# Head norms with a scale per token, a last output that comes out with tokens on partitions, and a second pass of the residual's products

## The diff under test

In the first mixer the division is left out of the head's output: the norm cancels a scale per token, so the epsilon is multiplied by the squared denominator instead (`bound` squared times `eps`, a product added to the sum of squares). Sums of squares are formed with tokens on partitions (one or two columns per block of 128 tokens), so roots and reciprocals are 128 x 8 and 128 x 4; ScalarE widens the reciprocals and TensorE turns them back by a product with the identity. The gated tile gets a second buffer and `gate_mixed` moves ahead of `norms`. The residual's products are run twice, the second pass starting the banks anew. The last feed-forward's output is formed with tokens on partitions, with the residual added by products with the identity; squares, roots and scales go block by block. The diff is cut; placements of tiles, names of semaphores and the waits of the stores are left out.

```diff
         r_f, r_i, r_e, r_sum = [place(f"row{n}", [T], at_a2 + (2 + n) * KB2) for n in range(4)]
-        ml_a, ml_b, gm_a, gm_b = [place(f"tile{n}", [T], at_a2 + (2 + n) * KB2) for n in range(4)]
+        ml_a, ml_b, gm_0, gm_b = [place(f"tile{n}", [T], at_a2 + (2 + n) * KB2) for n in range(4)]
+        gm_a = [gm_0, place("gm_1", [T], at_a + 15 * KB2)]
+        bound = place("bound", [T], at_a2 + 7 * KB2)
+        roots, over_root = [place(name, [3 * TB], at_a2 + 6 * KB2 + at) for name, at in (("roots", 512), ("over_root", 640))]
         g_col = place("g_col", [TB, H1], at_a2 + 6 * KB2)
...
                 if h:
-                    pe.wait_ge(gated_root, h)
+                    pe.wait_ge(gated_ready, h)
                 for b in range(TB):
...
                 if h:
-                    pe.wait_ge(h_root, h)
+                    pe.wait_ge(yg_ready, h)
+                    pe.wait_ge(ym_ready, h)
                 for j in range(TB):
...
+                def block(tile, b):
+                    return tile[:, b * P:b * P + P]
                 pe.wait_ge(gated_sq, h + 1)
-                nc.tensor.matmul(bank[7][:], cols(con, C_COLS, "blocks64"), gm_b[:], start=True, stop=True) \
-                    .then_inc(gated_ss, 1)
+                pe.wait_ge(den_ready, DEN_READY + h + 1)
+                for b in range(TB):
+                    mm = nc.tensor.matmul(bank[6][:, 2 * b:2 * b + 2], block(gm_b, b), cols(con, C_COLS, "blocks64")[:, 0:P:64],
+                                          start=True, stop=True)
+                mm.then_inc(gated_ss, 1)
                 if h + 1 < H1:
...
                 pe.wait_ge(h_sq, h + 1)
-                nc.tensor.matmul(bank[6][:], ones, ml_b[:], start=True, stop=True).then_inc(h_ss, 1)
+                for b in range(TB):
+                    nc.tensor.matmul(bank[5][:, b:b + 1], block(ml_b, b), ones[:, 0:1], start=True, stop=False)
+                    mm = nc.tensor.matmul(bank[5][:, b:b + 1], block(bound, b), eps, start=False, stop=True)
+                mm.then_inc(h_ss, 1)
+                pe.wait_ge(g_wide, G_WIDE + h + 1)
+                for b in range(TB):
+                    mm = nc.tensor.matmul(block(bank[6], b), block(gm_b, b), ident, start=True, stop=True)
+                mm.then_inc(g_spread, 1)
+                pe.wait_ge(h_wide, H_WIDE + h + 1)
+                for b in range(TB):
+                    mm = nc.tensor.matmul(block(bank[5], b), block(ml_b, b), ident, start=True, stop=True)
+                mm.then_inc(h_spread, 1)
...
             pe.wait_ge(y_lo_ready, 8)
-            pe.wait_ge(h_root, H1)
-            pe.wait_ge(gated_root, H1)
             for half in range(2):
...
-            for c in (0, 1, 2, 3, 4, 7, 5, 6):
-                if c == 5:
-                    pe.wait_ge(y_left, ROUNDS)
-                if c == 6:
-                    pe.wait_ge(y_right, ROUNDS)
-                for b in range(TB):
-                    nc.tensor.matmul(of_block(c, b), res[:, b, c * P:c * P + P], ident, start=b == 0, stop=False)
+            def residual_first(stop):
+                for c in (0, 1, 2, 3, 4, 7, 5, 6):
+                    if c == 5:
+                        pe.wait_ge(y_left, ROUNDS)
+                    if c == 6:
+                        pe.wait_ge(y_right, ROUNDS)
+                    for b in range(TB):
+                        nc.tensor.matmul(of_block(c, b), res[:, b, c * P:c * P + P], ident, start=b == 0,
+                                         stop=stop and b == TB - 1)
+            residual_first(True)
+            residual_first(False)
             for b in range(TB):
...
                             if q == per_half - 1 and d < 3:
+                                mm.then_inc(row_done, 1)
+                        mm.then_inc(unit_used, 1)
+            def last_rows(n0, n_chunks, ready, bank_free):
+                per_half = -(-n_chunks // 4)
+                lead = n_chunks - 4 * (per_half - 1)
+                for half in range(2):
+                    for q in range(per_half):
+                        n = n0 + half * per_half + q
+                        unit_wait(n)
+                        for b in range(TB):
+                            rows, tokens = bank[4 * half + b], slice(b * P, b * P + P)
+                            if q == 0:
+                                if half == 0:
+                                    bank_free(b)
+                                for c in range(4):
+                                    nc.tensor.matmul(rows[:, c * P:c * P + P], hs[:, 4 * half + c, tokens], ident,
+                                                     start=c == 0, stop=False)
+                            for k in range(4 if q else lead):
+                                c = lead + 4 * (q - 1) + k if q else k
+                                if half == 0 and b == 0:
+                                    ready(c)
+                                w = slice(k * 512, k * 512 + 512)
+                                mm = product(rows[:], hid2_hi[:, c, tokens], hid2_lo[:, c, tokens],
+                                             w_hi[:, n % 2, w], w_lo[:, n % 2, w], False, c == n_chunks - 1)
+                            if q == per_half - 1 and b < TB - 1:
                                 mm.then_inc(row_done, 1)
...
                     unit(u1 + j, base + FA + j)
+                if l == 1:
+                    last_rows(u1 + FC - FA, FC - FA, hidden_ready(FA), lambda b: pe.wait_ge(f_prod, base + FC - 1 + b // 2))
+                    return
                 out_rows(u1 + FC - FA, FC - FA, lambda c: (hid2_hi[:, c], hid2_lo[:, c]), hidden_ready(FA),
...
-            for half in range(2):
-                pe.wait_ge(h_added, 44 + 4 * half)
-                for b in range(TB):
-                    for c in range(4):
-                        mm = nc.tensor.transpose(bank[4 * half + b][:, c * P:c * P + P], hs[:, 4 * half + c, b * P:b * P + P],
-                                                 ident)
-                    mm.then_inc(fin_turned, 1)
...
                 if h:
-                    if h >= 2:
-                        act.wait_ge(y_lo_ready, 2 * h - 2)
                     act.wait_ge(num_ready, h)
-                    nc.scalar.activation(ml_a[:], bank[5][:], ACT.Abs).then_inc(nq_abs, 1)
+                    nc.scalar.activation(bound[:], bank[5][:], ACT.Abs).then_inc(nq_abs, 1)
                     act.wait_ge(gated_ready, h)
-                    nc.scalar.activation(gm_b[:], gm_a[:], ACT.Square).then_inc(gated_sq, 1)
+                    nc.scalar.activation(gm_b[:], gm_a[(h - 1) % 2][:], ACT.Square).then_inc(gated_sq, 1)
                 if h < H1:
...
                 if h:
+                    act.wait_ge(h_ready, h)
+                    nc.scalar.activation(ml_b[:], ml_a[:], ACT.Square)
+                    nc.scalar.activation(bound[:], bound[:], ACT.Square).then_inc(h_sq, 1)
                     act.wait_ge(gated_ss, h)
-                    nc.scalar.activation(gm_b[:], bank[7][:], ACT.Sqrt, scale=1.0 / 64, bias=eps).then_inc(gated_root, 1)
-                    act.wait_ge(h_ready, h)
-                    nc.scalar.activation(ml_b[:], ml_a[:], ACT.Square).then_inc(h_sq, 1)
+                    nc.scalar.activation(roots[:, 0:2 * TB], bank[6][:, 0:2 * TB], ACT.Sqrt, scale=1.0 / 64, bias=eps) \
+                        .then_inc(gated_root, 1)
                     act.wait_ge(h_ss, h)
-                    nc.scalar.activation(ml_b[:], bank[6][:], ACT.Sqrt, scale=1.0 / P, bias=eps).then_inc(h_root, 1)
+                    nc.scalar.activation(roots[:, 2 * TB:], bank[5][:, 0:TB], ACT.Sqrt, scale=1.0 / P).then_inc(h_root, 1)
+                    act.wait_ge(g_inverse, G_INVERSE + h)
+                    nc.scalar.activation(gm_b[:].rearrange("p (n c) -> p n c", c=64),
+                                         over_root[:, 0:2 * TB].unsqueeze(2).to_broadcast([P, 2 * TB, 64]), ACT.Copy) \
+                        .then_inc(g_wide, 1)
+                    act.wait_ge(h_inverse, H_INVERSE + h)
+                    nc.scalar.activation(ml_b[:].rearrange("p (b t) -> p b t", b=TB),
+                                         over_root[:, 2 * TB:].unsqueeze(2).to_broadcast([P, TB, P]), ACT.Copy) \
+                        .then_inc(h_wide, 1)
                     act.wait_ge(yg_ready, h)
-                    nc.scalar.activation(u_hi[:, 3 + h], gm_a[:], ACT.Copy).then_inc(yg_hi, 1)
+                    nc.scalar.activation(u_hi[:, 3 + h], gm_a[(h - 1) % 2][:], ACT.Copy).then_inc(yg_hi, 1)
                     act.wait_ge(ym_ready, h)
...
                     return
-                for n in range(u1 + FC - FA, u1 + FC - FA + 6):
-                    if n + 1 < N_UNITS:
-                        split(n + 1)
+                n0 = u1 + FC - FA
+                def row_square(half, b):
+                    if b < TB - 1:
+                        act.wait_ge(row_done, 30 + 3 * half + b + 1)
+                    else:
```

(97 more changed lines are left out.)

## What the kernel has to compute

```python
def head_rms(x):
    return x * lax.rsqrt(jnp.mean(x * x, axis=-1, keepdims=True) + EPS)

# mLSTM, per head: s = scores * decays
h = numer / jnp.maximum(jnp.abs(nq), jnp.exp(-m_t))[..., None]
h_m = jax.nn.sigmoid(o_pre) * h
y_m = head_rms(h_m) * g_mlstm_out              # 4 heads of 128
gated = u * mix
y_g = head_rms(gated) * g_gmlp_out             # 8 groups of 64
y = jnp.concatenate([y_m, y_g], axis=-1) @ w_out
...
h = h + hierarchical_moe(rms_norm(h, norm2_g))  # two experts per token
h = rms_norm(h, final_g)
...
# second block, layer 1
h = h + swiglu_ffn(rmsnorm(h, norm_ffn), ffn_w_in, ffn_w_down)
return rmsnorm(h, final_norm)
```

## Baseline

| what | us |
|---|---|
| median of three runs | 2344.38 |
| profiled execution | 2342.92, of it the span 2341.0 |
| TensorE busy | 2085.6 (89% of the span) |
| VectorE busy | 945.5 (40%) |
| ScalarE busy | 669.5 (29%) |
| chain: end of a head's sums to the next head's sums | 12.3 (227.64 to 239.93) |
| chain: end of the last head's sums to the output products | 15.7 (248.20 to 263.90) |
| chain: last product's end to the span's end | 18.3 (2322.67 to 2341.0) |
| store of one output block, issue to landing | 2.6 |

### One profiled run, no edit

One profiled execution on the slowest core, in us unless ns is written; L12 is line 12 of the kernel. 1 busy time (PEld: TensorE's weight loads), 2 busy tenths in 40 slices (PEclk: granted clock), 3 DMA queues, 4 the chain that ended last, 5 costly groups with the idle time before them and its releaser, 6 DMA issues.

```text
span 2341.0 us, 25524 instructions
## 1 busy us (share of the span) xinstructions
PE 2085.6 (89%) x10048; PEld 1523.4 (65%) x10048; DVE 945.5 (40%) x1144; ACT 669.5 (29%) x843; POOL 367.4 (16%) x354
## 2 busy tenths in 40 slices
PE   6997755787777778999989999999999999999997
PEld 5884542332223226888867888887788977888876
DVE  5428641000000004677765332334775434432333
ACT  3433220000000003566654221223222333221222
POOL 0000002000000000555541110111343101100100
PEclk9998777999999999999999999999999999999999
DMA  5220144999999995211112222223222322232220
GB/s 201 85 96 1 67 197 192 422 422 421 421 421 421 421 421 203 73 55 64 64 61 90 90 90 92 98 98 108 90 73 91 144 72 90 90 108 90 90 90 37
DMA packets 57639, 378.08 MB, mean 162 GB/s; under 512 B 8944, under 2 KB 9040, under 8 KB 13904
## 3 DMA queue, kind: packets, MB, share of 16 engines
q1 hardware_dynamic: 51120, 363.02, 39.6%
q0 software_dynamic: 6432, 13.83, 1.7%
HBM read 370.99 MB, written 15.26 MB: 165 GB/s over the span
## 4 chain that ended last, share of the span: by engine, by line
PE 63%; DMA 19%; DVE 9%; issue 5%; ACT 3%; POOL 1%; SPq 0%; DVEq 0%; POOLq 0%; ACTq 0%
PE bank L543 18%; PE bank L544 18%; PE bank L545 18%; DMA moe_w<-weights_in 17%; PE bank L762 3%; DVE o_tmp L2084 1%; DVE w_lo L1640 1%; POOL k_rot L2474 1%; PE bank L836 1%; PE bank L739 1%; DVE k_dec L2060 1%; PE bank L660 1%; DMA x_rows<-token_rows,slots 1%; PE bank L1129 1%; DVE tile L1757 1%
## 5 line engine op out<-in xcount | busy, mean ns | idle before, releaser
L543 PE MATMUL bank<-u_hi,w_hi 128*128 128x512 f32 x1216 | 488.6, 402 | 0.7 <-issue 0.7
L544 PE MATMUL bank<-u_lo,w_hi 128*128 128x512 f32 x1216 | 480.8, 395 | 0.0
L545 PE MATMUL bank<-u_hi,w_lo 128*128 128x512 f32 x1216 | 480.4, 395 | 0.0
L1640 DVE TENSOR_TENSOR w_lo<-raw,w_hi 128x2048 fp32r<-128x2048 f32 x96 | 231.7, 2413 | 285.7 <-ACT w_hi L1188 285.4
L739 PE MATMUL bank<-moe_w,xe 128*64 128x512 f32 x1088 | 259.3, 624 | 91.0 <-DMA moe_w<-weights_in 89.9
L543 PEld LDWEIGHTS bank<-u_hi,w_hi 128*128 128x128 f32 x1216 | 228.5, 188 | 57.2 <-issue 3.5
L544 PEld LDWEIGHTS bank<-u_lo,w_hi 128*128 128x128 f32 x1216 | 228.4, 188 | 55.6 <-issue 2.4
L545 PEld LDWEIGHTS bank<-u_hi,w_lo 128*128 128x128 f32 x1216 | 228.2, 188 | 55.8
L1188 ACT ACTIVATE w_hi<-raw 128x2048 fp32r<-128x2048 f32 x96 | 183.6, 1913 | 273.6 <-PE bank L545 272.7
L739 PEld LDWEIGHTS bank<-moe_w,xe 128*64 128x64 f32 x1088 | 90.5, 143 | 259.0 <-issue 258.8
L543 PE MATMUL bank<-w_hi,u_hi 128*128 128x256 f32 (+1 forms) x512 | 154.6, 302 | 12.5 <-DVE u_lo L1775 6.8
(11 more groups left out here) (406 smaller groups left out, 2752.5 us busy)
## 6 DMA issues: line engine op xcount, KB each, us to landing
moe_w<-weights_in SPq DMA_DIRECT2D x204, 1024.0 KB, 25.2
raw<-weights_in SPq DMA_DIRECT2D x128, 1024.0 KB, 4.8
y_pairs<-pair_rows SPq DMA_DIRECT2D x4, 1024.0 KB, 7.9
res<-x_in SPq DMA_DIRECT2D x1, 2048.0 KB, 7.9
token_rows<-xn POOLq DMA_DIRECT2D x1, 2048.0 KB, 8.7
v_rows<-vals SPq DMA_DIRECT2D x2, 1024.0 KB, 4.3
vals<-v_rows SPq DMA_DIRECT2D x2, 1024.0 KB, 6.9
out<-out_tile SPq DMA_DIRECT2D x4, 512.0 KB, 2.6
```

The source lines that it names most:

```text
L543: nc.tensor.matmul(out_ap, a_hi, b_hi, start=first, stop=False)
L544: nc.tensor.matmul(out_ap, a_hi, b_lo, start=False, stop=False)
L545: return nc.tensor.matmul(out_ap, a_lo, b_hi, start=False, stop=last)
L1640: nc.vector.tensor_tensor(w_lo[:, n % 2], raw[:, n % RAW], w_hi[:, n % 2].bitcast(F32), ALU.subtract) \
```

## On the chip

The edit hardly moved the run time (-0.32%).

The changed kernel takes 2336.78 us (median of six runs, 2333.53 to 2338.96) where the kernel before took 2344.49 us beside it. The ratio is 0.9968, with a 95% interval of 0.9958 to 0.9977: 7.5 us faster, 5.4 to 9.8. The profiled execution took 2336.96 us, with a span of 2335.0 us (2341.0 before).

What follows compares the result with a forecast made beforehand. It took nothing as limited by total work, each of three places having its own chain: mixer -5, residual 0, output -5, sum -10, set to -9 for missed waits. Predicted 2335.5 us, range 2327 to 2342.

Steps and rivals of the forecast that it cites:

- The output: After the last product: 18.3 us become about 6, -12.3; 32 residual products join TensorE's path, +7.4; net -5 us.
- The mixer's repeats: First mixer, three head repeats: VectorE's relief mostly becomes a new wait; -2 to +1.5 us each, likeliest -0.5.
- The rival that named a longer chain at the lower clock: First mixer: lengthened TensorE chain costs 5 us a head, spreads eat last head's gain; near 2352 us; slower 0.08.
- The last head's end: First mixer, 15.7 us from last head's sums to output products: loses two long reciprocals, shrinks by about 4 us.
- The mixer's terms: First mixer: three repeats at likeliest -0.5 us each and the last head's end at about -4, summed as -5 us.
- The second pass: Residual, ahead of the pair rows: overruns the 5.52 us wait by 1.9, may give back 2.0 by warm engine: 0.
- waits that no row named: Whole kernel: a little allowed for missed waits, turning the sum of -10 us into -9.

## Afterwards

### Why the prediction was right, and where it was off

The forecast was 2335.5 us and faster; measured were 2336.78 us and a ratio of 0.9968. What made the kernel faster is the new last output, 5.2 us alone (0.9978 to the kernel before), and then the new first mixer, 3.7 us alone (0.9984); the second pass of the residual's products gives nothing and probably takes some of it back. The three taken alone add up to 6.8 us (5.2 + 3.7 - 2.1) where 7.5 were measured.

- **The output, forecast -12.3 behind the last product and +7.4 ahead of it.** The end fell from 18.3 to 5.8 us, since one block's square, root and scaling are left instead of eight squares in a row and four blocks. The residual's products went on TensorE's path in full: with them left out that stretch took 369.0 us instead of 375.8. So -12.6 and +6.8. Nothing hides there because TensorE waits for nothing in the last feed-forward.
- **The mixer's repeats, forecast a likeliest -0.5 us each, with a longer wait and perhaps faster first products.** They fell from 20.42, 20.44 and 20.46 to 20.20, 20.04 and 19.83. VectorE's work in a head halved (19.9 to 9.6 us), and a reciprocal of 3.3 us put back at the end of each of three heads left the repeats behind it at 20.05 and 19.79: VectorE was relieved into waits. In two repeats the time from one head's sums to the next grew by 1.9 and 2.2 us, and the first products took 2.40 instead of 4.60, at a granted clock of 1.00 instead of 0.50; in the first repeat it grew by 0.6, and they took 4.09. The gain of a repeat is the small difference of the two and hangs on the clock: with the mixer's change alone the third repeat took 21.29 us, as its first products took 4.58 at a clock of 0.52. The rival that named a longer chain at the lower clock, 5 us a head, did not come.
- **The last head's end, forecast -4.** It fell from 15.8 to 12.8 us. Two reciprocals of 3.27 us and one of 3.36 left it; narrow products (one column wide), in part at the lower clock, a widening copy and the products that spread its result came in. The size was 1 us off. The mixer's terms came to -5.5, though -5 was put down for them; -4.3 was measured.
- **The second pass, forecast 0: the step that failed.** In its own place it did what was said, and a bit better: the pair products started 1.5 us later behind the first residual product and took 2.4 less, so -0.9. But over the whole kernel it does not come out at 0. Alone it made the kernel 2.1 us slower by the ratio (1.0009, interval 0.9999 to 1.0019); taken out of the changed kernel, it left 2331.55 us (ratio 0.9947 where the changed one has 0.9968), some 5 us faster. In the profiled runs the loss lies in the attention stage, 700 us later and untouched: 246.2 to 249.1 us in the four traces with the full pass, 244.6 to 244.9 in the four without it or anything in its place. In the changed kernel 1.3 of the 4.5 us more than before are a longer wait for the values that come back by DMA (2.35 against 1.06 us), and 3.2 are products behind short waits at a lower granted clock (6.73 us at 0.75 against 5.13 at 1.00, and 4.75 at 0.64 against 3.12 at 1.00). The filled wait is not shown to be the cause: with 32 products placed in another wait instead of the pass that stage took 246.0 and the kernel 2338.77, and with half of the extra pass the stage took 241.9. What decides the whole loss stays open, the fall of the clock above all; the term was argued from its own stretch alone.

That the sum of -9 came so near the -7.5 measured is in part luck: the cost of the pass was not in it and the mixer was put 0.7 us too high, but the output was put 0.9 us too low (-4.9 where -5.8 came) and 1 us was taken off for waits that no row named.

### What to carry to other kernels

Where one engine is nearly full in a loop and another not far behind (19.9 and 15.9 of 20.4 us here), halving the work of the first buys only what the other's chain leaves: count the new chain before the saved work. A serial tail can be worth more than the engine time that removes it, even at the price of products on a full TensorE, as 12.6 for 6.8 us here. And a product that fills a wait has to be timed over the whole kernel, with repeats, before it is kept: the shorter stretch alone did not show what it cost.

### What the runs showed of the hardware

The attention stage took 241.9 to 249.1 us in the ten traces. In one place VectorE and GpSimd contend. Timelines of the changed kernel, VectorE and then GpSimd:

```profile
1810.38 11.90 DVE L1716 TENSOR_TENSOR w_lo<-raw,w_hi 128x2048 fp32r<-128x2048 f32 x1 [7.48 <-ACT w_hi L1243]
1823.53 2.29 DVE L1716 TENSOR_TENSOR w_lo<-raw,w_hi 128x2048 fp32r<-128x2048 f32 x1 [1.25 <-ACT w_hi L1243]
```

```profile
1808.61 4.07 POOL L2588 TENSOR_TENSOR prob<-prob,share 128x512 f32<-128x512 f32 x4
1812.65 7.48 POOL L2588 TENSOR_TENSOR prob<-prob,share_turned 128x1024 f32<-128x1024 f32 x4
```

The same two engines in the kernel that runs the residual's products one and a half times:

```profile
1809.69 3.46 DVE L1716 TENSOR_TENSOR w_lo<-raw,w_hi 128x2048 fp32r<-128x2048 f32 x1 [7.48 <-ACT w_hi L1243]
```

```profile
1807.93 6.13 POOL L2588 TENSOR_TENSOR prob<-prob,share 128x512 f32<-128x512 f32 x4
1814.02 7.49 POOL L2588 TENSOR_TENSOR prob<-prob,share_turned 128x1024 f32<-128x1024 f32 x4
```

The same subtraction takes 2.29 us alone, 11.90 when GpSimd's eight multiplications run to their end ahead of it, and 3.46 when GpSimd gives way once (6.13 instead of 4.07). Nine of the ten traces show the long form; the stage with the short one was 2.7 us shorter than the next best, and a wait of 2.8 us that TensorE has ahead of a weight product in the nine is missing there. Both the kernel before and the changed one show the long form, so it is not what sets their stages 4.5 us apart. The Trainium skill, GPSIMD Engine Reference, Specifications, says that GpSimd's interfaces to SBUF are shared with VectorE, with contention for instructions that have two inputs in SBUF. The subtraction is one, and the trace agrees (2.29 against 11.90 us).

What does set them apart begins with values that are written to memory and read back by DMA. TensorE's first products with them, and the DMA queues from the issue of the way back to 8.3 us later, after and then before:

```profile
1831.08 2.05 PE L1192 MATMUL bank<-prob,vals 128*128 128x128 f32 x8 [2.35 <-DMA vals<-v_rows]
q1 hardware_dynamic: 393, 2.96, 90.5%
q8 instruction: 1, 0.02, 0.7%
vals<-v_rows SPq DMA_DIRECT2D x1, 1024.0 KB, 8.2
```

```profile
1834.60 1.13 PE L1129 MATMUL bank<-prob,vals 128*128 128x128 f32 x8 [1.06 <-DMA vals<-v_rows]
q1 hardware_dynamic: 398, 3.00, 90.3%
vals<-v_rows SPq DMA_DIRECT2D x1, 1024.0 KB, 7.0
```

In the changed kernel a packet of instructions (q8) is loaded while the values travel, and they land 8.2 us after the issue instead of 7.0. In all ten traces the two go together: 8.2 to 8.5 us in the five with such a packet, 6.4 to 7.0 in the five without. The five are the kernels with 32 more products with the identity ahead of the stage, four as the second pass and one in another wait. That the packet delays the values, and that the number of instructions sets where it falls, is argued from this and not shown: no run moves the packet alone.

Behind short waits the granted clock can be at either level: the changed kernel's last 28 weighted products took 4.99 us behind a wait of 2.19, the kernel before's 3.36 behind one of the same length. The chain, and the window from these products to the output products, after and then before:

```profile
1878.56 4.99 PE bank L1192 x28
1878.56:1883.31 4.75, 4.75 (x29) 4.75 (x29) 0.69 (x1) 0.60 (x1) 0.00 (x0) 0.64 0.00 0
```

```profile
1880.48 3.36 PE bank L1129 x28
1880.48:1883.60 3.12, 3.12 (x28) 3.12 (x29) 0.65 (x1) 0.60 (x1) 0.00 (x0) 1.00 0.00 0
```

All ten traces have this wait of 2.19 us; the clock fell behind it in four, all with a second pass in full or in half, and stayed in six, one of them with the full pass. What decides it is not shown.

A product with the identity costs twice a transpose of the same block: eight instructions, four products, take 0.89 us in the new output, four transposes 0.45 in the old. The chain after and then before:

```profile
2266.07 0.89 PE bank L928 x8
```

```profile
2322.67 0.45 PE bank L1171 x4
```

The Trainium skill, TensorE: Matmul & The Clock Gate, Terms, has transpose mode as four times faster for float32. Here it was two times, by the rows, and the measurement decides.
